# Seven block products for the pooling and gate projections, and HGRN scores in packed 64x64 products

**Trace summary.** The page is one execution under the profiler, slowest core; times in us unless marked ns, Lnnn a source line. Parts: engine busy times, 40 slices in busy tenths (PEclk is TensorE's granted clock), DMA queues, the critical chain, the costliest instruction groups (busy, mean ns, idle before and its releaser), DMA issues. The chain is left out here.

```text
span 4433.4 us, 48172 instructions
## 1 busy us (share of the span) xinstructions
PE 3976.7 (90%) x20982; PEld 2527.0 (57%) x20982; DVE 1610.6 (36%) x2098; ACT 756.9 (17%) x966; POOL 145.6 (3%) x168
## 2 busy tenths in 40 slices
PE   6999999899999999997988986389998947999996
PEld 3444468644667776666874434178887433444442
DVE  2111200101677667765011493855564142000001
ACT  2000000201333334332021005301102010000001
POOL 0000000000000000000000000211110000000000
PEclk9999999999999999998999997579999968999998
DMA  3011010110000000001111111411010144787876
GB/s 126 29 48 38 29 74 35 63 38 29 29 29 29 28 28 28 14 33 58 39 72 57 38 38 34 128 63 38 20 38 30 38 194 179 299 320 295 323 293 226
DMA packets 83371, 393.13 MB, mean 89 GB/s; under 512 B 17936, under 2 KB 45840, under 8 KB 64656
## 3 DMA queue, kind: packets, MB, share of 16 engines
q1 hardware_dynamic: 78608, 374.04, 22.1%
q0 software_dynamic: 4608, 16.78, 1.5%
HBM read 344.13 MB, written 46.66 MB: 88 GB/s over the span
## 5 line engine op out<-in xcount | busy, mean ns | idle before, releaser
L688 PE MATMUL ps<-sb_ht,sb_ring 128*128 128x512 f32 x2176 | 943.3, 594 | 10.5 <-PEq L153 8.1
L688 PEld LDWEIGHTS ps<-sb_ht,sb_ring 128*128 128x128 f32 x2176 | 412.6, 191 | 527.2 <-issue 527.2
L501 PE MATMUL ps<-sb_ring,sb_zt 128*128 128x256 f32 x2048 | 446.8, 381 | 11.6 <-PEq L153 9.7
L384 PE MATMUL ps<-sb_ht,sb_ring 128*128 128x512 f32 x1024 | 441.1, 593 | 3.4 <-PEq L153 2.1
L2286 PE MATMUL ps<-sb_zt,sb_scr 128*128 128x512 f32 x1024 | 442.3, 592 | 1.1 <-ACT sb_scr L2350 1.1
L501 PEld LDWEIGHTS ps<-sb_ring,sb_zt 128*128 128x128 f32 x2048 | 390.8, 191 | 69.1 <-issue 16.1
L384 PEld LDWEIGHTS ps<-sb_ht,sb_ring 128*128 128x128 f32 x1024 | 194.3, 190 | 249.3 <-issue 249.3
L2286 PEld LDWEIGHTS ps<-sb_zt,sb_scr 128*128 128x128 f32 x1024 | 194.6, 190 | 245.6 <-issue 244.3
L2286 PE MATMUL ps<-sb_ring,sb_scr 128*128 128x512 f32 x512 | 228.1, 599 | 13.6 <-DMA sb_ring<-in_expert_gate 8.4
L789 PEld LDWEIGHTS ps<-sb_ring,sb_ht 128*128 128x128 f32 x2048 | 231.2, 192 | 7.6 <-issue 7.6
L789 PE MATMUL ps<-sb_ring,sb_ht 128*128 128x128 f32 x2048 | 231.3, 275 | 0.0
(11 more groups left out here) (332 smaller groups left out, 4395.5 us busy)
## 6 DMA issues: line engine op xcount, KB each, us to landing
sb_ring<-in_expert_gate SPq DMA_DIRECT2D x32, 2048.0 KB, 14.7
sb_zt<-in_expert_up SPq DMA_DIRECT2D x32, 2048.0 KB, 18.2
sb_zt<-in_expert_down SPq DMA_DIRECT2D x32, 2048.0 KB, 8.3
sb_ring<-in_hgrn_heads SPq DMA_DIRECT2D x16, 1536.0 KB, 6.7
sb_ring<-in_pool_in SPq DMA_DIRECT2D x8, 2048.0 KB, 8.5
sb_zt<-rwkv_operands SPq DMA_DIRECT2D x16, 768.0 KB, 5.0
sb_ring<-in_mix_in SPq DMA_DIRECT2D x5, 2048.0 KB, 7.4
sb_scr<-in_x SPq DMA_DIRECT2D x16, 512.0 KB, 6.8
```

Of the source, the lines that this page charges most:

```text
L384: last = nc.tensor.matmul(M.ps[:, unit % 4, half * 512:(half + 1) * 512], lhsT=w[:, k, m * P:(m + 1) * P], rhs=M.ht[:, k, half * 512:(half ...
L501: last = nc.tensor.matmul(bank(M, u % 8)[:, 0:cols], lhsT=zt[:, k, t * P:(t + 1) * P], rhs=w[:, k, :], start=k == 0, stop=k == kt - 1)
L688: last = nc.tensor.matmul(M.ps[:, unit, half * 512:(half + 1) * 512], lhsT=w[:, k, cols], rhs=M.ht[:, k, half * 512:(half + 1) * 512], sta ...
```

**Timings so far.**

| what | value |
|---|---|
| median of three runs | 4434.61 us |
| profiled execution, own time | 4435.22 us |
| span of its trace | 4433.4 us |
| TensorE matmul busy | 3976.7 us (90%), mean granted clock 0.943 |
| VectorE busy | 1610.6 us (36%) |
| ScalarE busy | 756.9 us (17%) |
| pooling projection and group products, 47 to 615 us | TensorE 562.98 of 568.00 us, VectorE 94.62 |
| HGRN gates, 847 to 1074 us | TensorE 224.19 of 227.00 us, VectorE 0.91 |
| HGRN heads, 1095 to 2062 us | TensorE 940.95 of 967.00 us, VectorE 683.31, ScalarE 349.32 |

**Reference program.**

```python
def pool_mixer(h, w_in, w_grp, scale, w_out):
    B, T, _ = h.shape
    u = h @ w_in
    v, gate = jnp.split(u, 2, axis=-1)
    p = multiscale_pool(v)
    m = jnp.einsum('btgc,gcd->btgd', p, w_grp).reshape(B, T, D_INNER) * scale
    return (m * jax.nn.silu(gate)) @ w_out

def hgrn2_chunk_scan(q, k, v, b):
    ...
        diff = jnp.where(causal[None, None, :, :, None], diff, -jnp.inf)
        A = jnp.einsum('bhtd,bhsd,bhtsd->bhts', qc, kc, jnp.exp(diff))
        o = (jnp.einsum('bhts,bhsv->bhtv', A, vc)
             + jnp.einsum('bhtd,bhdv->bhtv', qc * jnp.exp(bc), S))
    ...

def hgrn2_mixer(h, w_in, lb, norm_g, w_out):
    u = h @ w_in
    q, fz, i, gate = jnp.split(u, 4, axis=-1)
    ...
    return (o * jax.nn.silu(gate)) @ w_out
```

**Patch.** Two output tiles and both token halves are computed together. The 1024x256 weights are four blocks A11, A12, A21, A22 (input half by output tile) and the activations four blocks B11, B12, B21, B22. VectorE forms four sums of weight blocks for each pair of tiles and, once in a stage, four sums of activation blocks. TensorE computes seven block products of four matmuls each, in place of eight; three of them are added onto a PSUM bank that already holds another product. VectorE forms the outputs with five more additions for each pair. In the pooling layer the windows are formed tile by tile, in buffers for two tiles. In the HGRN heads the keys of each 64-token half meet the queries of that half only, and write partitions 0 to 63 or 64 to 127 of PSUM; one more set of products has the first half's keys against the second half's queries. VectorE picks five times for each head in place of twelve, into a compact tile that ScalarE places into the 128x128 score tiles. That compact tile occupies the end of ring slot 1, so only one chunk of the next projection is fetched ahead. In hgrn_gates the engines' programs follow the same pattern as in pool_layer, without windows and with two sets of weight sums.

```diff
+def block_product(nc, out, lhs, rhs, add=False):
+    kt = lhs.shape[1]
+    for k in range(kt):
+        last = nc.tensor.matmul(out, lhsT=lhs[:, k, :], rhs=rhs[:, k, :], start=k == 0 and not add,
+                                stop=k == kt - 1, skip_group_check=add)
+    return last
...
+    c = Cut(M.scr[:, :])
+    V = [c(LW) for _ in range(2)]
+    S = [c(LW) for _ in range(2)]
+    PL = c(GT * T, GT)
+    WG = c(4 * 512, 4)
+    WS = [c(4 * P, 4) for _ in range(4)]
+    B11, B12, B21, B22 = (M.ht[:, k:k + 4, t:t + 512] for k in (0, 4) for t in (0, 512))
+    TS = [B12] + [c(4 * 512, 4) for _ in range(3)]
     inv_count = M.c("inv_count")
     scale = M.p("pool_scale")
     steps = [0]
+    def blocks(q):
+        w = slot_view(M, (n0 + q // 2) % 2, KD, 512)
+        a, b = (slice((2 * (q % 2) + j) * P, (2 * (q % 2) + j + 1) * P) for j in range(2))
+        return w[:, 0:4, a], w[:, 4:8, a], w[:, 0:4, b], w[:, 4:8, b]
+    def banks(q):
+        return [bank(M, 4 * (q % 2) + j) for j in range(4)]
+    def out(q, i, n):
+        g, r = divmod(q, 4)
+        if r < 2:
+            return V[i][:, PADL + 512 * n:PADL + 512 * (n + 1)]
+        return M.zt[:, g * GT + 2 * (r - 2) + i, 512 * n:512 * (n + 1)]
...
+            def p1(q):
+                if q % 2 == 0:
+                    W.wait(pe, n0 + q // 2)
+                if q % 4 < 2 and q >= 4:
+                    pe.wait_ge(m_cp, q - q % 4 - GT + (1, 3)[q % 4])
+                elif q >= 2:
+                    pe.wait_ge(first, q - 1)
+                block_product(nc, banks(q)[0], blocks(q)[0], B11).then_inc(p1_mm, 1)
+            def weights_free(q):
+                pe.wait_ge(p3_mm, q)
+                pe.sem_inc(W.used, 1)
+            for q in range(4 * G):
+                g, r = divmod(q, 4)
+                a11, a12, a21, a22 = blocks(q)
+                S1, S2, S3, S4 = WS
+                T1, T2, T3, T4 = TS
+                a, b, c, d = banks(q)
+                if r == 0:
+                    p1(q)
+                if r < 3:
+                    p1(q + 1)
+                if r == 2:
+                    weights_free(q)
+                pe.wait_ge(w_sums, 4 * q + 2)
+                pe.wait_ge(h_sums, 3)
+                block_product(nc, b, S2, T2).then_inc(p6_mm, 1)
+                pe.wait_ge(w_sums, 4 * q + 3)
+                if r < 2 and g:
+                    pe.wait_ge(m_cp, 4 * (g - 1) + (2, 4)[r])
+                elif q >= 2:
+                    pe.wait_ge(mixed, 5 * (q - 2) + 4)
+                block_product(nc, c, S3, T3).then_inc(p7_mm, 1)
+                if r >= 2 or (g == 0 and q >= 2):
+                    pe.wait_ge(mixed, 5 * (q - 2) + 5)
+                block_product(nc, d, S1, T1).then_inc(p5_mm, 1)
+                pe.wait_ge(kept, q + 1)
+                block_product(nc, a, a12, B21, True).then_inc(p2_mm, 1)
+                pe.wait_ge(h_sums, 4)
+                pe.wait_ge(mixed, 5 * q + 2)
+                block_product(nc, c, a22, T4, True).then_inc(p4_mm, 1)
+                pe.wait_ge(w_sums, 4 * q + 4)
+                pe.wait_ge(mixed, 5 * q + 3)
+                block_product(nc, d, S4, B22, True).then_inc(p3_mm, 1)
+                if r < 3:
+                    continue
...
+                pe.wait_ge(pooled, GT * (g + 1))
                 for m in range(GT):
-                    free(unit)
+                    if m == 0:
+                        pe.wait_ge(first, q)
+                        pe.wait_ge(mixed, 5 * (q - 1) + 5)
+                    elif m == 2:
+                        pe.wait_ge(first, q + 1)
+                        pe.wait_ge(mixed, 5 * q + 5)
...
+            act.wait_ge(zeroed, 4)
+            for q in range(4 * G):
+                g, r = divmod(q, 4)
+                act.wait_ge(p1_mm, q + 1)
+                if r == 1:
+                    act.wait_ge(pooled, GT * g + 1)
+                elif r == 0 and g:
+                    act.wait_ge(pooled, GT * g)
+                nc.scalar.activation(out(q, 0, 1), banks(q)[0], ACT.Copy).then_inc(kept, 1)
+                act.wait_ge(p2_mm, q + 1)
+                nc.scalar.activation(out(q, 0, 0), banks(q)[0], (ACT.Copy, ACT.Silu)[r // 2]).then_inc(first, 1)
+                if r >= 2:
+                    tile = g * GT + 2 * (r - 2)
+                    act.wait_ge(mixed, 5 * q + 5)
+                    nc.scalar.activation(out(q, 0, 1), out(q, 0, 1), ACT.Silu)
+                    nc.scalar.activation(M.zt[:, tile + 1, :], M.zt[:, tile + 1, :], ACT.Silu).then_inc(g_cp, 1)
...
+            def weight_sums(q):
+                a11, a12, a21, a22 = blocks(q)
+                S1, S2, S3, _ = WS
+                if q % 2 == 0:
+                    W.wait(dve, n0 + q // 2)
+                if q:
+                    dve.wait_ge(p5_mm, q)
+                tt(S1, a21, a22, ALU.add).then_inc(w_sums, 1)
+                dve.wait_ge(w_sums, 4 * q + 1)
+                tt(S2, S1, a11, ALU.subtract).then_inc(w_sums, 1)
+                tt(S3, a11, a21, ALU.subtract).then_inc(w_sums, 1)
+            def last_weight_sum(q):
+                if q:
+                    dve.wait_ge(p3_mm, q)
+                dve.wait_ge(w_sums, 4 * q + 2)
+                tt(WS[3], blocks(q)[1], WS[1], ALU.subtract).then_inc(w_sums, 1)
...
+                w, v = WINDOWS[g], V[m % 2]
+                if m == 0 and g:
+                    dve.wait_ge(m_mm, GT * g)
+                src, span = v, 1
+                while span < w:
+                    dst = S[(span.bit_length() - 1) % 2]
+                    step(tt(dst[:, PADL:LW], src[:, PADL:LW], src[:, PADL - span:LW - span], ALU.add))
+                    src, span = dst, 2 * span
+                step(nc.vector.scalar_tensor_tensor(PL[:, m, :], src[:, PADL:LW], 1.0 / w, v[:, PADL:LW],
+                                                    ALU.mult, ALU.subtract))
+                head = src[:, PADL:PADL + w]
+                step(tt(head, head, inv_count[:, 0:w], ALU.mult))
+                tt(PL[:, m, 0:w], head, v[:, PADL:PADL + w], ALU.subtract).then_inc(pooled, 1)
+                dve.wait_ge(pooled, GT * g + m + 1)
...
+            T1, T2, T3, T4 = TS
+            tt(T3, B22, B12, ALU.subtract).then_inc(h_sums, 1)
+            dve.wait_ge(h_sums, 1)
+            tt(T1, B12, B11, ALU.subtract).then_inc(h_sums, 1)
+            dve.wait_ge(h_sums, 2)
+            tt(T2, B22, T1, ALU.subtract).then_inc(h_sums, 1)
+            weight_sums(0)
+            last_weight_sum(0)
+            dve.wait_ge(h_sums, 3)
+            tt(T4, B21, T2, ALU.subtract).then_inc(h_sums, 1)
+            for q in range(4 * G):
+                g, r = divmod(q, 4)
+                if r in (1, 2):
+                    dve.wait_ge(first, q)
+                    dve.wait_ge(mixed, 5 * q)
+                    window(g, 2 * (r - 1))
+                    window(g, 2 * (r - 1) + 1)
+                a, b, c, d = banks(q)
+                u2, u3 = out(q, 0, 1), out(q, 1, 1)
+                dve.wait_ge(kept, q + 1)
+                dve.wait_ge(p6_mm, q + 1)
+                tt(u2, u2, b, ALU.add).then_inc(mixed, 1)
+                dve.wait_ge(p7_mm, q + 1)
+                dve.wait_ge(mixed, 5 * q + 1)
+                tt(u3, u2, c, ALU.add).then_inc(mixed, 1)
+                dve.wait_ge(p5_mm, q + 1)
+                dve.wait_ge(mixed, 5 * q + 2)
+                tt(u3, u3, d, ALU.add).then_inc(mixed, 1)
+                if q + 1 < 4 * G:
+                    weight_sums(q + 1)
+                dve.wait_ge(p4_mm, q + 1)
+                tt(out(q, 1, 0), u2, c, ALU.add).then_inc(mixed, 1)
+                dve.wait_ge(p3_mm, q + 1)
+                dve.wait_ge(mixed, 5 * q + 4)
+                tt(u2, u2, d, ALU.add).then_inc(mixed, 1)
+                if q + 1 < 4 * G:
+                    last_weight_sum(q + 1)
+                if r < 3:
+                    continue
...
 def hgrn_gates(nc, M, W, n0, w_gate, prefetch=()):
-    summed, copied = M.semaphore("hgrn_gates_summed"), M.semaphore("hgrn_gates_copied")
...
+    TS = [c(4 * 512, 4) for _ in range(4)]
+    WS = [[c(4 * P, 4) for _ in range(4)] for _ in range(2)]
+    MIX = [[c(512) for _ in range(3)] for _ in range(2)]
...
+            p1(0)
+            for q in range(PAIRS):
+                a11, a12, a21, a22 = blocks(q)
+                S1, S2, S3, S4 = WS[q % 2]
+                T1, T2, T3, T4 = TS
+                a, b, c, d = banks(q)
+                if q + 1 < PAIRS:
+                    p1(q + 1)
+                if q >= 2 and q % 2 == 0:
+                    pe.wait_ge(end_d, q)
+                    pe.sem_inc(W.used, 1)
+                pe.wait_ge(w_sums, 4 * q + 2)
+                pe.wait_ge(h_sums, 2)
+                block_product(nc, b, S2, T2).then_inc(mid2, 1)
+                pe.wait_ge(w_sums, 4 * q + 3)
+                pe.wait_ge(h_sums, 3)
+                if q >= 2:
+                    pe.wait_ge(mixed, 5 * (q - 2) + 4)
```

(197 more changed lines are left out.)

132 lines of the change are left out of this document (46 added, 86 removed).

**After the run.** Run time went down by 3.0%.

The changed kernel takes 4300.26 us (median of four runs, 4293.96 to 4303.33) against 4434.31 us before (four runs beside them). The ratio is 0.9696, with a 95% interval of 0.9679 to 0.9713. That is 134 us less; the forecast was 151 us less (4284 us), with a range of 4262 to 4345 us.

A forecast was written before the change was run, and what follows sets the result against it. TensorE was taken to bound all three stages, busy 97 to 99% of each. Pooling 55, gates 28 and heads 72 us, less 4 us for sums and additions, made 151 us less: 4284 us, range 4262 to 4345 us.

The forecast's parts named there:

- VectorE keeps up everywhere: Per pair of tiles, VectorE needs 19 us against TensorE's 24; in the heads its chain is some 3 us shorter, staying hidden.
- The seven products: In the pooling projection and the gates an eighth of TensorE's instructions goes: 55 us and 28 us less.
- the forecast eighth of 441 us: Pooling projection: 1024 instructions take 441.1 us on TensorE, and an eighth goes, 55 us.
- 4 us for first sums and last additions: Pooling and gates together: VectorE's first sums and last additions cost about 4 us.
- The speed of the packed scores: Heads' scores: 64x64 products in two column halves start 0.028 us apart; 160 paired instructions take 4.7 us.
- the one-in-six rival: Heads' scores: halves do not overlap, each instruction takes 0.057 us, scores gain nothing, about 4356 us; chance one in six.
- The sum behind the 4.5: One head: outputs start about 7.8 us after the scores instead of 12.3, so 4.5 us less.
- the step that failed: HGRN heads: the 4.5 us saved in one head counted 16 times, 72 us less.

**Why the prediction was right, and where its sum was off.**

The prediction said: TensorE bounds the pooling projection, the gates and the heads; the seven block products give back 83 us less 4 us of added waits; the 64x64 score products run in pairs and give back 72 us; VectorE keeps up everywhere; 4284 us. The measured time is 4300.26 us against 4434.31 us, 134 us less.

**The main cause.** TensorE executes less in three stages that it bounds. By the traces the pooling projection got 57.6 us shorter, the gates 27.9 us and the heads 45.5 us. On the chip, the block products with the scores left as they were took 4341.95 us, 91 us less than before, and the packed scores bring the rest, 42 us.

**The seven products: right, and slightly better than forecast.** In pooling TensorE's busy time went from 551.5 to 496.4 us, exactly the forecast eighth of 441 us, and in the gates from 222.9 to 194.6. Most of the 4 us for first sums and last additions did not appear: the idle time of TensorE fell in pooling, from 4.6 to 2.2 us, and was 2.7 and then 3.1 us in the gates. The two together gave 85.5 us where 79 were forecast. Some of the cost shows at the end of the gates: ahead of the heads TensorE waits 3.1 us in place of 1.8, the granted clock is 0.50 from 988.62 to 992.03 us, and the heads' first products take 1.7 us longer.

**VectorE: right.** Its busy time in the pooling stage doubled, from 94.6 to 197.9 us, in a stage of 498.5 us, and no wait of TensorE on it is recorded there.

**The speed of the packed scores: right.** This was the step with the one-in-six rival, that two column halves do not overlap. Instructions of 64 columns start in pairs, one for each half, every 0.058 us when they alternate between the halves, which is 0.029 us for each (forecast 0.028). They start 0.058 us apart within one half when the kernel issues the halves one after the other, which made it 39 us slower (4339.35 us, one run). The Trainium skill says in "TensorEngine Tiling (Array Packing)", section "Tiling Modes", that different tiles can execute in parallel; the traces agree, with 0.029 against 0.058 us. In a steady head, the way from the transposes to the first output product fell from 13.2 to 8.8 us, 4.4 us less where 4.5 were forecast. The sum behind the 4.5 was not complete: it has 7.8 us from the scores to the first output product, but its named terms (products 4.7 and 0.9, pick 0.44, two copies 1.2) make 7.2. The trace has 7.9: the last product starts 0.5 us before the pick, and about 0.1 us lies between pick, copies and output product.

**A gain not in the sum.** A steady head lost another 0.8 us, so that it takes 55.7 us in place of 60.9. TensorE used to stand for 0.3 to 0.4 us ahead of the transposes, on the last value product; the weights are now released behind the transposes, and that wait is no longer in the trace. From the start of that value product to the first transpose it was 0.70 us and is 0.11. Another 0.3 us went in the output products (3.8 to 3.5 us until the next head's projection), where a wait of 0.2 us on VectorE's states is gone in most heads. The forecast had none of this, some 13 us over 16 heads, and by it the total came nearer to 4284 us than the step that failed would have let it: there luck helped.

**The step that failed: 72 us for the heads.** The sum took the saving of one head sixteen times and put nothing against it for loading TensorE's longer code. 16 heads at 5.2 us each are 83 us, yet the stage gave 45.5. Of the missing 38 us, 35 are that cost; most of the rest is the slower first products of the stage. The five times that TensorE's loop over pairs of heads jumps back, the next head starts 5.8, 6.5, 7.8, 6.1 and 6.8 us late, 33 us in all, and two heads lose 1.8 and 0.5 us more. The trace puts the first 3.8 to 4.3 us of each down to "issue", no releaser known, and behind each of these standstills TensorE works for 2.9 to 6.2 us at a granted clock of 0.50, that is 1.2 GHz.

The cause is the loading of TensorE's code. Its loop body grew from 1376 to 1696 recorded matmuls and weight loads in an iteration (688 and 848 of each kind), because 48 full products in each head became 88 smaller ones, each with weights of its own. In 400 us of the heads (1400 to 1800 us) the DMA queue that carries instructions moved nothing before and 0.49 MB after, and at each of the five standstills one of its packets starts within 0.2 us of the moment at which TensorE stops. Two runs bear it out from both sides. With TensorE's heads written out without a loop, all waits on semaphores unchanged, the kernel took 4273.51 us, 27 us less. And the kernel before, with its projections issued as three shorter matmuls in place of one so that the body has 1888 such instructions, got late starts at the same five jumps (3.1 to 5.9 us) and took 4464.19 us, 31 us more than before, for no added columns. The rival, a wait on a semaphore or on weights released later, is out: both runs left those as they were, and one lost the late starts while the other gained them.

The Trainium skill has a mechanism of this kind in "Runtime: NRT & Kernel Launch", section "Instruction fetch mechanics": code arrives in blocks of 16 KiB of 256 instructions, prefetch is sequential, and a taken branch whose target is outside the current window of two blocks stalls until that block is fetched. The trace agrees on the blocks, 30 packets with 0.49 MB together, 16 KB each, and on the stall. It does not agree on the window: the kernel before jumps back over 1376 recorded matmuls and loads, more than five blocks, with no packet and no wait. The same section gives TensorE's store as 2048 instructions. By that figure 1696 should fit; the runs show that 1376 recorded matmuls and loads did stay and 1696 did not. Waits, counters and branches, which the trace does not count as busy, come on top of these numbers, so where exactly the limit lies stays open.

**What to carry to other kernels.**

Where TensorE bounds a stage, fewer columns turn into time one for one, and VectorE's additions for it cost nothing while it is far from busy (198 of 498 us here). Before cutting products into smaller ones inside a loop, count the instructions of the loop body as well as the columns: a body that was no longer held cost 6 to 8 us at each jump back in this kernel (3 to 6 us in the kernel before with a longer body), and the straight program waited 1 to 2 us at five places. In a profile, look for the queue of kind "instruction" in the stretch of the loop; if it moves packets in every iteration, the body is too long. Products that use half of the columns should alternate between the halves.

**What the runs showed of the hardware that was not expected.**

- A jump back to code no longer held costs more than the load. In the changed kernel there are 3.8 to 4.3 us of standstill and then 2.9 to 6.2 us of work at the lower clock, 5.8 to 7.8 us late in all. With the longer loop in the kernel before, the lower clock came behind three of the five pauses, and where it did not the head was 3.1 and 3.2 us late. Before the change the same jump costs nothing that the trace shows, and no instruction packets move.
- The length of the pause differs: 2.8 to 3.1 us of "issue" with the longer loop in the kernel before, 2.7 to 3.0 us where the halves of the scores are issued in turn, 3.8 to 4.3 us where they alternate. Where it is long, two instruction packets start within 0.6 us of each other at its beginning (1254.48 and 1255.00 us at the first, where TensorE stops at 1254.93); where it is short, one packet starts and the one before it is at least 5 us older. That the second packet makes the pause longer is not tested.
- The loop moves more code than the straight program: 30 packets in 400 us, about 9 for each pair of heads, against 24, between 6 and 7 for each pair.
- The straight program waits for its code only where instructions are shortest: all five waits of 1 to 2 us lie inside the scores, where a matmul and its weight load start every 0.029 us on average.
- Products for one column half overlap with those for the other at each turn even when they are issued in runs: 0.046 us for each on average against 0.058 within a run.
